# Transformer block on 8 cores: one more raw buffer, memory sums from a second copy of the memory, products moved from GpSimd to VectorE, other turn matmuls, and other places for 30 stages

**Profile.** The page is one execution under the profiler, slowest core; times in us unless marked ns, Lnnn a source line. Parts: engine busy times, 40 slices in busy tenths (PEclk is TensorE's granted clock), DMA queues, the critical chain, the costliest instruction groups (busy, mean ns, idle before and its releaser), DMA issues.

```text
span 920.7 us, 8893 instructions; the slowest of 8 cores (911.8 to 920.7 us)
## 1 busy us (share of the span) xinstructions
PE 776.5 (84%) x3422; PEld 611.5 (66%) x3422; DVE 699.3 (76%) x511; ACT 589.8 (64%) x503; POOL 100.4 (11%) x87
## 2 busy tenths in 40 slices
PE   5999998999999985699988797877878776777776
PEld 4887877878888864487776676655656555555554
DVE  3787668676776778988873789977787777787776
ACT  4756565556556677667673688776667666766664
POOL 3530002000000008101220600000000000000000
PEclk9999999999999998799996899999999999899998
DMA  8978886867777797799999989999999999999993
GB/s 229 323 214 259 277 270 215 265 228 250 246 240 252 239 290 260 214 334 336 341 330 322 273 279 338 340 333 340 342 331 342 340 345 333 342 345 340 332 314 116
DMA packets 41514, 268.43 MB, mean 292 GB/s; under 512 B 4864, under 2 KB 5632, under 8 KB 9984
## 3 DMA queue, kind: packets, MB, share of 16 engines
q1 hardware_dynamic: 41184, 267.80, 89.1%
q10 hardware_dynamic: 288, 0.06, 0.0%
HBM read 267.32 MB, written 0.52 MB: 291 GB/s over the span
## 4 chain that ended last, share of the span: by engine, by line
PE 40%; DMA 28%; DVE 17%; ACT 9%; issue 4%; SPq 2%; POOL 0%; ACTq 0%; DVEq 0%; POOLq 0%
DMA raw<-w_stream 19%; DVE w_lo L827 10%; DMA late_raw<-w_stream 9%; PE light_ps L1207 7%; PE light_ps L1208 6%; ACT w_hi L576 5%; PE heavy_ps L1136 3%; DVE late_lo L827 3%; PE heavy_ps L1119 3%; PE heavy_ps L1138 3%; PE heavy_ps L1137 3%; PE heavy_ps L1121 3%; PE heavy_ps L1120 3%; PE heavy_ps L1152 2%; PE heavy_ps L1154 2%
## 5 line engine op out<-in xcount | busy, mean ns | idle before, releaser
L827 DVE TENSOR_TENSOR w_lo<-raw,w_hi 128x2048 fp32r<-128x2048 f32 (+1 forms) x162 | 348.7, 2164 | 124.8 <-ACT w_hi L576 124.5
L576 ACT ACTIVATE w_hi<-raw 128x2048 fp32r<-128x2048 f32 (+1 forms) x162 | 286.2, 1783 | 129.4 <-PE light_ps L1208 84.2
L1207 PE MATMUL light_ps<-w_hi,act 128*128 128x512 f32 x312 | 132.7, 425 | 46.9 <-DVE w_lo L827 44.8
L827 DVE TENSOR_TENSOR w_lo<-late_raw,w_hi 128x2048 fp32r<-128x2048 f32 (+1 forms) x59 | 122.8, 2094 | 34.4 <-ACT w_hi L576 34.2
L1208 PE MATMUL light_ps<-w_lo,act 128*128 128x512 f32 x312 | 126.4, 405 | 0.0
L576 ACT ACTIVATE w_hi<-late_raw 128x2048 fp32r<-128x2048 f32 (+1 forms) x59 | 101.9, 1736 | 33.4 <-DMA late_raw<-w_stream 28.3
L1207 PEld LDWEIGHTS light_ps<-w_hi,act 128*128 128x128 f32 x312 | 60.8, 195 | 73.4 <-DVE w_lo L827 59.6
L1207 PE MATMUL light_ps<-w_hi,hidden 128*128 128x512 f32 x132 | 58.8, 445 | 25.0 <-DVE w_lo L827 24.9
L1207 PE MATMUL light_ps<-w_hi,h 128*128 128x512 f32 x192 | 76.2, 397 | 3.3 <-DVE w_lo L827 3.3
L1208 PE MATMUL light_ps<-w_lo,h 128*128 128x512 f32 x192 | 74.9, 390 | 0.0
L561 POOL TENSOR_TENSOR t<-x,par 128x256 f32<-128x256 f32 x12 | 13.9, 1158 | 505.6 <-DVE x L827 476.6
(11 more groups left out here) (232 smaller groups left out, 1299.2 us busy)
## 6 DMA issues: line engine op xcount, KB each, us to landing
raw<-w_stream SPq DMA_DIRECT2D x172, 1024.0 KB, 11.6
late_raw<-w_stream SPq DMA_DIRECT2D x69, 1024.0 KB, 22.4
raw<-w_stream SPq DMA_DIRECT2D x20, 256.0 KB, 13.0
raw<-x_t SPq DMA_DIRECT2D x3, 1024.0 KB, 14.8
late_raw<-w_stream SPq DMA_DIRECT2D x8, 256.0 KB, 15.7
raw<-x_t SPq DMA_DIRECT2D x4, 256.0 KB, 8.4
raw<-mem_t SPq DMA_DIRECT2D x1, 1024.0 KB, 12.6
late_raw<-mem_t SPq DMA_DIRECT2D x1, 1024.0 KB, 4.8
```

What stands on the lines that cost most here:

```text
L576: return nc.scalar.activation(dst, src, ACT.Copy, **kw)
L827: return nc.vector.tensor_tensor(dst, a, b, op)
L1207: mm(dst, tokens, hi, start=k == 0, stop=False)
```

**Old kernel.**

| | before |
|---|---|
| time, median of 3 | 923.3 us (921.92 to 923.32) |
| profiled execution, its own time | 922.53 us |
| its span on the slowest core (of 8: 911.8 to 920.7) | 920.7 us |
| TensorE matmul, busy | 776.5 us (84%) |
| VectorE, busy | 699.3 us (76%) |
| ScalarE, busy | 589.8 us (64%) |
| GpSimd, busy | 100.4 us (11%) |
| moved by DMA | 268.43 MB, mean 292 GB/s |

**Task.**

```python
h = rmsnorm(x, norm_mix_g)                      # x * rsqrt(mean(x*x) + eps) * gain
q_a, k_a, v_a, q_b, k_b, v_b = split(h @ w_in)  # widths 1024, 256, 256, 1024, 1024, 1024
o_a = swa_sink_attention(rope(q_a), rope(k_a), v_a, sinks)     # chunked window, 16 heads
o_b = stick_breaking_attention(q_b, k_b, v_b)                  # strictly causal, 16 heads
gates = sigmoid(h @ w_gate + b_gate).reshape(B, S, 2, D)
x = x + (gates[:, :, 0] * (o_a @ w_branch_a) + gates[:, :, 1] * (o_b @ w_branch_b)) @ w_out
hc, mem_n = rmsnorm(x, norm_cross_g), rmsnorm(mem, norm_mem_g)
x = x + memory_cross_attention(hc, mem_n, w_xq, w_xkv, w_xo)   # 4 heads of 128
hf = rmsnorm(x, norm_ffn_g)
x = x + (silu(hf @ w_g) * (hf @ w_u)) @ w_down                 # hidden width 5632
return rmsnorm(x, final_norm_g)
```

**Patch.**

- Three tables of the window attention and other small tiles (`kv_a`, `ka`, `ka_swap`, `cos_t`, `sin_t`, `ang`, `swa_mask`, `rstd`) lie side by side, and a raw buffer `keys_raw` is laid over them, used once the last keys are out of PSUM. So three late raw buffers are there before the feed-forward part instead of two; one of them joins 6 units after the first late unit, two join 8 units after it.
- The sum of squares of the memory is no longer made on GpSimd from the transposed memory, but by ScalarE from a second copy in natural layout (rows on partitions), with the sum taken along: two more transfers of 1 MB ahead of the second and third keys unit, and two activations. The memory itself comes two turns later.
- The products with the norm weights (`t = x * gain`) after `out` and `x_out`, and the gate bias, move from GpSimd to VectorE.
- The turns of `q_a`, `q_b` and `gate` are transposes of both halves, which VectorE adds in two operations; the factor 1/rms is taken by ScalarE in the copy `y`.
- The stages get places of their own for the issue order of TensorE, ScalarE and VectorE (`MOVED`), and the sigmoid of the gates comes one or two units later.

The diff, cut to its core:

```diff
@@ -140,21 +143,26 @@
 X_PARTS, MEM_PARTS = 4, 2
-MEM_AFTER = TURN["k", PAIRS - 1] + 7
+MEM_LATER = 9
+MEM_AFTER = TURN["k", PAIRS - 1] + MEM_LATER
 MEM_BEFORE = [RUN_BEFORE[MEM_AFTER] + 1 + 3 * m for m in range(MEM_PARTS)]
+MEM_ROWS_BEFORE = (STREAM.index(("k", 1)), STREAM.index(("k", 2)))
 ARRIVALS = []
 for i, unit in enumerate(STREAM):
     if unit[0] == "v" and unit[1] < X_PARTS:
         ARRIVALS.append(("x_in", unit[1]))
     if i in MEM_BEFORE:
         ARRIVALS.append(("mem_in", MEM_BEFORE.index(i)))
+    if i in MEM_ROWS_BEFORE:
+        ARRIVALS.append(("mem_rows_in", MEM_ROWS_BEFORE.index(i)))
     ARRIVALS.append(("unit", i))
 ARRIVAL_OF = {arrival: n for n, arrival in enumerate(ARRIVALS)}
 RAW_SLOTS = 5
-RAW_LATE = [(FIRST_LATE + 6, H_FREE), (FIRST_LATE + 6, H_FREE)]
+LATE_AT = [8, 6, 8]
+RAW_LATE = [(FIRST_LATE + LATE_AT[0], "keys"), *((FIRST_LATE + at, H_FREE) for at in LATE_AT[1:])]
 RAW_LATE += [(TURN["mem", 7] + 8, end_of("x_q", 0)), (TURN["mem", 7] + 9, TURN["mem", 7])]
...
@@ -175,8 +183,23 @@
+MOVED = {("copy", 13): (0, 1, 0), ("copy", 15): (0, 2, 0), ("copy", 26): (1, 0, 0), ("copy", 30): (0, 1, 0),
+         ("gate_sigmoid", 0): (1, 0, 0), ("k_out", 7): (0, 0, -1), ("mem_stats", 0): (2, 0, 0),
+         ("norm", 1): (0, 1, 0), ("sb_exp", 6): (0, 2, 0), ("sb_scores", 6): (1, 0, 0), ("sb_soft", 6): (0, 1, 0),
+         ("sb_sum", 7): (0, 0, -1), ("sb_turn", 3): (0, 2, 0), ("sb_turn", 5): (1, 0, 0),
+         ("sb_turn", 6): (1, 0, 0), ("sb_values", 1): (-1, 0, 0), ("sb_values", 2): (-1, 0, 0),
+         ("split", 23): (0, 1, 2), ("split", 26): (1, 1, 0), ("split", 27): (0, 2, 0), ("split", 28): (0, 0, 2),
+         ("turn", 12): (0, 0, -1), ("turn", 28): (-1, 0, 0), ("turn", 31): (0, 0, -1), ("x_k", 0): (1, 0, 0),
+         ("x_values", 0): (0, 1, 0)}
+
+
+last_turn = {}
+
+
 def stage(turn, name, n=0):
-    STAGES[turn].append((name, n))
+    turn = min(turn + MOVED.get((name, n), (0, 0, 0))[0], UNITS - 1)
+    last_turn[name] = max(turn, last_turn.get(name, 0))
+    STAGES[last_turn[name]].append((name, n))
...
@@ -215,7 +238,20 @@
-ONE_BANK = ("turn", "sb_scores", "sb_turn", "sb_values", "norm", "mem_stats", "x_turn", "x_values")
+def in_order(engine):
+    placed, last = [], {}
+    for turn in range(UNITS):
+        for name, n in STAGES[turn]:
+            at = RUN_BEFORE[turn] + MOVED.get((name, n), (0, 0, 0))[engine]
+            last[name] = max(at, last.get(name, 0))
+            placed.append((last[name], (name, n)))
+    return sorted(placed, key=lambda place: place[0])
+
+
+ON_ACT, ON_DVE = in_order(1), in_order(2)
+
+
+ONE_BANK = ("turn", "sb_scores", "sb_turn", "sb_values", "norm", "x_turn", "x_values")
 TWO_BANKS = ("stats", "swa_scores", "swa_turn", "swa_values", "x_k", "x_scores")
...
@@ -301,24 +337,28 @@
         gates = sb("gates", [P, 2 * KT, T])
-
-        raw = [sb(f"raw{n}", [P, UK * BW]) for n in range(RAW_SLOTS)] + late_raw
-        w_hi = [sb(f"w_hi{n}", [P, UK * BW], F32R) for n in range(SLOTS)] + late_hi
-        w_lo = [sb(f"w_lo{n}", [P, UK * BW], F32R) for n in range(SLOTS)] + late_lo
-
+        with ExitStack() as a:
+            keys_raw = sb("keys_raw", [P, UK * BW], F32, a)
         kv_a = sb("kv_a", [P, 2 * KV_W])
         ka = sb("ka", [P, 2, P])
         ka_swap = sb("ka_swap", [P, 2, P])
         cos_t, sin_t, ang = sb("cos_t", [P, P]), sb("sin_t", [P, P]), sb("ang", [P, P])
+        swa_mask = sb("swa_mask", [P, P])
+        rstd = sb("rstd", [P, S])
+        late_raw = [keys_raw, late_raw0, late_raw1, late_raw2, late_raw3]
+
+        raw = [sb(f"raw{n}", [P, UK * BW]) for n in range(RAW_SLOTS)] + late_raw
+        w_hi = [sb(f"w_hi{n}", [P, UK * BW], F32R) for n in range(SLOTS)] + late_hi
+        w_lo = [sb(f"w_lo{n}", [P, UK * BW], F32R) for n in range(SLOTS)] + late_lo
+
         oa = sb("oa", [P, PAIRS, 2 * T], F32R)
         ob = sb("ob", [P, PAIRS, 2 * T], F32R)
         y = [sb(f"y{n}", [P, BW]) for n in range(2)]
         mask = sb("mask", [P, S])
-        swa_mask = sb("swa_mask", [P, P])
-        rstd = sb("rstd", [P, S])
         rstd_col = sb("rstd_col", [P, TT, 2])
-        mem_sum = sb("mem_sum", [P, NM])
-        mem_rstd = sb("mem_rstd", [P, 2, 2])
+        rstd_twice = sb("rstd_twice", [P, 2])
+        mem_sum = sb("mem_sum", [P, MEM_PARTS])
+        mem_rstd = sb("mem_rstd", [P, MEM_PARTS])
         red, sq_sums = sb("red", [P, T]), sb("sq_sums", [P, 2, T])
...
@@ -426,12 +467,17 @@
                         sp_.wait_ge(mem_lo, KT // 2 * (at_ + 1))
+                    elif was == "mem_rows_in":
                         sp_.wait_ge(mem_squared, at_ + 1)
                     else:
                         sp_.wait_ge(lo_done, at_ + 1)
                 elif RAW_SLOT[n] >= RAW_SLOTS:
-                    sp_.wait_ge(unit_done, RAW_LATE[RAW_SLOT[n] - RAW_SLOTS][1] + 1)
+                    after = RAW_LATE[RAW_SLOT[n] - RAW_SLOTS][1]
+                    if after == "keys":
+                        sp_.wait_ge(k_ready, PAIRS)
+                    else:
+                        sp_.wait_ge(unit_done, after + 1)
                 dst = raw[RAW_SLOT[n]]
...
@@ -448,6 +494,8 @@
                         .then_inc(raw_in[RAW_SLOT[n]], 16)
+                elif kind == "mem_rows_in":
+                    sp_.dma_start(dst[:], memRows[i, :, :]).then_inc(raw_in[RAW_SLOT[n]], 16)
                 elif kind == "mem_in":
...
@@ -497,27 +545,13 @@
                 pool.wait_ge(summed, u + 1)
-
-            def mem_part(m):
-
-                n = ARRIVAL_OF["mem_in", m]
-                part = raw[RAW_SLOT[n]][:].rearrange("p (k s) -> p k s", k=KT // 2)
-                squares = kv_x[:].rearrange("p a b -> p (a b)").rearrange("p (k s) -> p k s", k=KT // 2)
-                pool.wait_ge(raw_in[RAW_SLOT[n]], 16 * RAW_USE[n])
-                nc.gpsimd.tensor_tensor(squares, part, part, ALU.mult).then_inc(mem_squared, 1)
-                pool.wait_ge(mem_squared, m + 1)
-                for width in (4, 2, 1):
-                    link(nc.gpsimd.tensor_tensor(squares[:, 0:width, :], squares[:, 0:width, :],
-                                                 squares[:, width:2 * width, :], ALU.add))
-                if m == 0:
-                    link(nc.gpsimd.tensor_copy(mem_sum[:], squares[:, 0, :]))
-                else:
-                    nc.gpsimd.tensor_tensor(mem_sum[:], mem_sum[:], squares[:, 0, :], ALU.add).then_inc(mem_summed, 1)
+            nc.gpsimd.tensor_copy(own_sum.rearrange("p (a t) -> p a t", a=2), over_tiles(sq_sum[:, 0:T], 2))\
+                .then_inc(sum_twice, 1)
             def add_squares(kind, n):
                 if kind == "x_out" and n == 0:
-                    pool.wait_ge(stat_done, 3)
+                    pool.wait_ge(stat_done, 2)
                 tiles_ = slice(NB * n, NB * (n + 1))
...
@@ -548,20 +579,16 @@
                     tiles_ = slice(NB * n, NB * n + NB)
-                    if kind == "gate":
+                    if kind in ("out", "x_out"):
+
                         drained_by(pool, "turn", i)
-                        nc.gpsimd.tensor_tensor(gates[:, tiles_, :], gates[:, tiles_, :],
-                                                over_tokens(B_GATE + NB * n, NB), ALU.add).then_inc(biased, 1)
-                    elif kind in ("out", "x_out", "down"):
+                        add_squares(kind, n)
+                    elif kind == "down":
                         drained_by(pool, "turn", i)
-
-                        pool.wait_ge(act_lo, {"out": TO_X_Q, "x_out": TO_FFN, "down": TO_END}[kind])
-                        gain = {"out": G_CROSS, "x_out": G_FFN, "down": G_FINAL}[kind]
-                        nc.gpsimd.tensor_tensor(t[:, tiles_, :], x[:, tiles_, :], over_tokens(gain + NB * n, NB),
+                        pool.wait_ge(act_lo, TO_END)
+                        nc.gpsimd.tensor_tensor(t[:, tiles_, :], x[:, tiles_, :], over_tokens(G_FINAL + NB * n, NB),
                                                 ALU.mult).then_inc(gained, 1)
-                        if kind != "down":
-                            add_squares(kind, n)
...
@@ -654,19 +682,19 @@
                     nc.scalar.preload_act_table_set("sigmoid_and_others")
-                    ac.wait_ge(biased, 8)
+                    drained_by(ac, "turn", NUMBER["gate", 6])
+                    drained_by(ac, "turn", NUMBER["gate", 7])
                     nc.scalar.activation(gates[:], gates[:], ACT.Sigmoid).then_inc(gates_ready, 1)
                 elif name == "mem_stats":
                     nc.scalar.preload_act_table_set("sqrt_and_others")
-                    ac.wait_ge(stat_done, 2)
-                    sqrt(mem_rstd[:].rearrange("p a b -> p (a b)"), bank_of("mem_stats")[:, 0:4])\
-                        .then_inc(drained[BANKS["mem_stats", 0][0]], 1)
+                    ac.wait_ge(mem_squared, MEM_PARTS)
+                    sqrt(mem_rstd[:], mem_sum[:]).then_inc(mem_rooted, 1)
                 elif name == "split":
```

(88 more changed lines are left out.)

13 lines of the change are left out of this document (7 added, 6 removed).

**Forecast.** It took TensorE to bound 200 to 300 us, VectorE 350 to 380 us, and the weight stream from about 400 us. Terms of about 8, 3.1 and 1 to 2 us sum to 12, taken as 11: 912 us, range 905 to 920.

**Effect.** New time over old: 0.9886, so faster.

The changed kernel takes 913.3 us (median) against 922.6 us for the kernel before, a ratio of 0.9886 with a 95% interval of 0.9848 to 0.9924. The profiled execution took 908.98 us, with a span of 907.2 us on its slowest core. DMA moved 270.52 MB, the 2.1 MB of the second copy of the memory more than before. Here and in the experiments a plain median is over all runs, while a ratio and its interval leave out the runs in which one die was slower than the other at a lower clock, so the two can differ.

The account below looks back on a forecast made before the run.

Parts of the forecast that it names:

- the first term: Around 350 to 380 us: without GpSimd's memory sums, VectorE's low halves of memory and weights get shorter, about 8 us.
- the third: Second hole, 480 to 560 us: the shorter way to the norms gives 1 to 2 us.
- The first hole: 350 to 380 us, VectorE the limit: 12.1 us of idle DMA beside GpSimd's memory sums, not expected to close wholly.
- The additional raw buffer: Stream of weights: one more raw buffer lets it run 1 MB ahead, 3.1 us at 338 GB/s.
- The second hole: 480 to 560 us, DMA at 0.92: 6.4 us idle, not expected to close wholly.
- The two more transfers in the first part: First part, bound by TensorE: they fit where DMA has 22 us of 100 to spare.
- the strongest way to a slower kernel: First part: memory rows occupy two raw buffers, TensorE starves, VectorE keeps the holes: 927 us; slower at 0.07.

Follow-up runs that it names:

- run 1: The text given has no run of this name, so no change or time can be stated for it.

**Why the prediction held, and where its steps were off.**

The forecast was 912 us, 11 us less than the 923.3 us of the first measurement of the kernel before. Measured were 913.3 us against 922.6 us, 9.3 us less. The forecast added up three terms: 8 us from the end of the memory sums on GpSimd, 3.1 us from one more raw buffer, and 1 to 2 us from a shorter way to the norms. The moved stage places had no term. It expected the gain in two holes, stretches in which DMA runs empty: the first around 350 to 380 us, the second around 480 to 560 us. The direction and the main mechanism were right. That the number came so close is in part luck: the first term was too small, the third did not show, and the moved places, without a term, brought some 8 us of gain and 9 us of loss.

**The main cause: the memory sums on GpSimd slowed VectorE.** The forecast took 8 us for this (8.7 us, less about 1 us for the products that VectorE takes on), from the low halves of the memory that took 0.94 us and more beside GpSimd and 0.47 us alone, in a stretch where VectorE was busy throughout and DMA ran empty. The kernel before with nothing but these sums moved to ScalarE took 931.0 us against 943.1 us on the same chip, ratio 0.9891 (0.9853 to 0.9929). On cores whose first 200 us ran at full clock (two of this kernel) the cross attention started 9.7 us earlier and the matmuls ended 11.1 us earlier (895.4 against 906.5). The opposite test agrees: 24 us of GpSimd instructions without use, put into the changed kernel, made eight of these low halves take 11.1 us again in place of 3.2 us, and moved the end by 13.0 us. So the term was 10 to 12 us. Two readings made it too small. The eight low halves took 3.25 us undisturbed and not 8 x 0.47 us, as each starts before the last one ends, so 7.4 us were lost on them and not 6.9. And the weights' low halves beside GpSimd were priced at 1.8 us by a mean over eight of which seven were undisturbed, while the one left and two outside that group, of 4.3, 3.6 and 3.4 us against 2.28 us, come to 4.5 us. That makes 11.9 us from the trace of the kernel before alone.

The Trainium skill, in "SBUF — State Buffer", section "Who interferes with whom", says that a VectorE instruction with two SBUF inputs contends with a GpSimd instruction that reads SBUF, since its second input comes through a read interface that both use, and that one with at most one SBUF input, outside the modes that use both port pairs, does not. The traces agree: beside GpSimd the low halves (both inputs in SBUF) went from 0.47 to 0.94 us and up to 3.8 us, while a product with one input in PSUM took the same 0.41 us as elsewhere.

**These sums are not the whole gain.** On one chip, on cores whose first part was slow alike, the kernel with the sums alone ended its matmuls at 916.3 us and the changed kernel at 909.3 us. Over different chips, on cores at full clock, the two are 1.6 us apart (895.4 and 893.8). So the other parts together brought between 2 and 7 us, after the loss in the second hole.

**The first hole was said to close in part; it closed wholly.** DMA was idle for 11.7 us of the 60 us from 340 to 400 us before and for 0.0 us after. With the sums alone 2.7 us were left. The rest needed no single one of the other parts: without the additional buffer 0.6 us were idle, without any moved place 0.3 us.

**The additional raw buffer was priced at 3.1 us, one transfer at the full rate.** The changed kernel without it ended its matmuls 5.0 us later on cores at full clock (898.8 against 893.8), but on another chip, and one kernel differed by 4.5 us between two chips. So the runs point to a gain from the buffer of about that size, and do not tell 3.1 us from 5.0 us. For the first hole it was not needed.

**The second hole was said to shrink by 1 to 2 us by the shorter way to the norms, and by the buffer's part; this step missed.** DMA was idle there for 6.4 us before (4.0 to 8.0 over the cores, from 470 to 550 us) and for 8.8 us after (5.6 to 12.0). What keeps it open is the table of moved stage places, which the forecast left out of its sum without a reason. Eleven of its places, from the cross attention to the first feed-forward blocks, delay the last low halves of the activations ahead of that part (518.8 against 506.1 us) and the factor of the norm (525.4 against 512.4 us), 9 us each once the 3.7 us by which the scores of these cores already differed are taken off. Without these eleven the kernel took 917.3 us against 926.6 us for the changed one on the same chip, the matmuls ended 8.9 us earlier on cores at full clock, and idle DMA fell to 2.4 us. The places before the gates go the other way: with no place moved the cross attention started 7.5 us later than in the changed kernel, and with only the early ones moved it started 0.7 us earlier. What single place does it was not tried. Whether the products with the norm weights gain anything on VectorE stays open: with them back on GpSimd no loss was measured (0.9847, 0.9789 to 0.9905).

**The two more transfers in the first part were said to be free, and were.** On cores at full clock the kernel with the sums alone started the last copy of the keys at 331.0 us, as the kernel before did at 331.1 us, with 2 MB more moved by then. That also rules out the strongest way to a slower kernel, that the memory rows starve TensorE in the first part (927 us).

**What to carry to other kernels.**

Where VectorE bounds a stretch, look at what GpSimd does beside it, even if nobody waits for GpSimd: compare the same VectorE instructions beside it and alone, single ones and not means over a group, and move the work to ScalarE or to a stage where VectorE has slack. In a kernel that ends in a DMA-bound stream, add up the idle time of DMA; each hole is worth what of it can be closed. Places of stages are to be priced for each hole by itself: a table that is neutral on the whole here hid some 8 us of gain (478.1 against 469.9 us at the scores) and 9 us of loss.

**What the runs showed of the hardware that was not expected.**

The granted clock of TensorE differed from core to core in the first 200 us of the same kernel. The sums alone on a core at full clock, and on another at 0.85 (us, busy PE, PEld, DVE, ACT, POOL, clock, DMA share, GB/s; the first line of each is from 0 to 100 us):

```profile
0.00:100.00 100.00, 86.95 (x371) 70.58 (x372) 69.11 (x67) 60.28 (x61) 28.19 (x23) 1.00 0.84 258
100.00:200.00 100.00, 96.79 (x461) 79.57 (x460) 69.81 (x53) 59.95 (x49) 6.35 (x3) 1.00 0.84 263
```

```profile
0.00:100.00 100.00, 90.68 (x339) 73.63 (x340) 66.78 (x65) 57.50 (x59) 25.59 (x23) 0.85 0.76 241
100.00:200.00 100.00, 99.47 (x425) 83.48 (x425) 64.92 (x48) 51.93 (x43) 5.73 (x2) 0.85 0.74 243
```

The 0.85 is a mean: from 20 to 180 us this core was at 0.81, and at 1.00 before and after. Cores 6 and 7 of the same execution were at 0.81 in these 160 us too, while cores 4 and 5, on the same die, stayed at 1.00; TensorE was busy all the while on either kind (79 and 78 us of the 80 us from 20 to 100 us). In the first 200 us the slow core did 764 matmuls in place of 832, and its last keys were done at 345.9 us against 331.1 us. This cost 15 us in the part that TensorE bounds. In the part that DMA bounds a lower clock cost less: without the late places, the way from the scores to the end took 416.2 us on a core granted 0.81 from 500 to 880 us, and 412.6 us on one granted 0.93 and 0.94 there.
